# Streaming the first projections by feature chunk, and a new order of the recurrence's gates

## The diff under test

The modulation's rows for shift and scale, `in_small` and the recurrence's input weights are loaded chunk by chunk. Six banks (cq, ckr, lx0 to lx3) are opened by matmuls with zeros, and each chunk of h is added to all six as it becomes ready. The sums of squares of x are made over 256 columns in place of two. ScalarE takes over the copies of lx and kv, the first tap of the convolution and the squares of cq and ckr. lg0 to lg2 move ahead of qp, lg3 ahead of lr. On VectorE ada4's dots move from behind the recurrence to behind the convolution, and all eight recurrence gates move behind the normalization of q and k. On ScalarE the merge gates move between the decays.

```diff
@@ make_plan
-    pl = [("ss1", "D", []), ("ss1r", "D", []), ("cq", "D", []), ("ckr", "D", ["in_small"]), ("lx0", "D", []), ("sscq", "D", [])]
-    pl += [(f"lx{i}", "D", [f"in_lx{i // 2}"] if i % 2 else []) for i in range(1, 4)]
+    pl = [("ss1", "D", []), ("cq", "D", []), ("ckr", "D", ["in_small"])]
+    pl += [(f"lx{i}", "A", ["in_lxa", "in_lxb"] if i == 3 else []) for i in range(4)]
+    pl += [("lg0", "A", []), ("sscq", "D", []), ("lg1", "A", ["in_lg0"]), ("lg2", "A", [])]
     pl += [(f"qp{t}{i}", "A", []) for t in range(2) for i in range(2)]
-    pl += [(f"kv{t}{i}", "D", ["qkv"] if (t, i) == (1, 1) else []) for t in range(2) for i in range(2)]
+    pl += [(f"kv{t}{i}", "A", ["qkv"] if (t, i) == (1, 1) else []) for t in range(2) for i in range(2)]
+    pl += [("lg3", "A", ["in_lg1"])]
     pl += [(f"lr{i}", "A", ["gates"] if i == 7 else []) for i in range(8)]
-    pl += [(f"lg{i}", "A", [f"in_lg{i // 2}"] if i % 2 else []) for i in range(4)]
@@ SyncE
+        sp.dma_start(xT[:, :, :], g["xT"]).then_inc(x_in, 16)
...
+        for c in range(DC):
+            load_chunk(f"ada{c // 4}", c % 4, D, shift_loaded[c])
+            load_chunk(f"ada{2 + c // 4}", c % 4, D, scale_loaded[c])
+            load_chunk("in_small", c, A0, small_loaded[c])
+            load_chunk("in_lxa" if c < 4 else "in_lxb", c % 4, D, lx_loaded[c])
...
@@ TensorE
+        STREAMED = ("cq", "ckr", "lx0", "lx1", "lx2", "lx3")
+        opening = xT[:, 0:2, :].rearrange("p c t -> p (c t)")
         pe.wait_ge(zero_ready, 1)
+        pe.wait_ge(x_in, 16)
+        for name in STREAMED:
+            nc.tensor.matmul(begin(name)[:, :], zero, opening, start=True, stop=False)
         b = begin("ss1")
...
+        for k in range(DC):
+            if k % 2 == 0:
+                pe.wait_ge(square_ready, k // 2 + 1)
+            last = nc.tensor.matmul(b[:, 0:T], ones, sqx[:, k, :], start=(k == 0), stop=(k == DC - 1))
+        done(last)
+        keep_running("lg0", 5, opening)
+        w = slab3(DC, A0)(slot_view(SLOT[SLAB_AT["in_small"]]))
+        for k in range(DC):
+            end = k == DC - 1
+            pe.wait_ge(small_loaded[k], 16)
+            pe.wait_ge(h_ready, H_BASE[0] + k + 1)
+            for t in range(TT):
+                last = nc.tensor.matmul(bank("cq")[:, t * T:(t + 1) * T], w[:, k, t * P:(t + 1) * P], hT[:, k, :],
+                                        start=False, stop=end and t == 1)
...
+            pe.wait_ge(lx_loaded[k], 16)
+            for i in range(4):
+                for t in range(TT):
+                    f0 = (2 * i + t) * P
+                    last = nc.tensor.matmul(bank(f"lx{i}")[:, t * T:(t + 1) * T], w_lx[:, k, f0:f0 + P], hT[:, k, :],
+                                            start=False, stop=end and t == 1)
...
+        feature_pair("lg0", slab3(8, 512)(slab("in_lg0")), 0, hT, DC)
         b = begin("sscq")
@@ ScalarE
+        A(lsq[:, 2, :], take("ckr")[:, 0:T], ACT.Square).then_inc(lora_sq, 1)
+        wait_emptied(act, "cq")
+        A(lsq[:, 0:2, :], cq[:, :, :], ACT.Square).then_inc(lora_sq, 1)
+        act.wait_ge(lru_const, 2)
+        for i in range(4):
+            freed(A(lx[:, 2 * i:2 * i + 2, 3:3 + T], take(f"lx{i}")[:, :].rearrange("p (c t) -> p c t", c=2), ACT.Copy))
+            wait_emptied(act, f"lx{i}")
+            for c in (2 * i, 2 * i + 1):
+                A(xc[:, c, :], lx[:, c, 0:T], ACT.Identity, bias=C("conv_b", c), scale=C("conv_w", c)).then_inc(conv_first, 1)
+            if i == 0:
+                lora_root()
...
         for c in range(DC):
-            act.wait_ge(gate_val, c + 1)
             act.wait_ge(input_scale, c + 1)
             A(lxm[:, c, :], dec[:, c, :], ACT.Tanh, scale=small[:, 6, c:c + 1]).then_inc(decay_ready, 1)
             A(dec[:, c, :], dec[:, c, :], ACT.Exp, scale=small[:, 7, c:c + 1]).then_inc(decay_ready, 1)
+            if c % 2:
+                merge_gate(c // 2)
@@ VectorE
+        def chunk_dots(c):
...
+                V.tensor_tensor_reduce(out=w, in0=w, in1=crow[:, :], scale=1.0, scalar=0.0, op0=ALU.mult, op1=ALU.add,
+                                       accum_out=mod[:, 0, at:at + 1]).then_inc(piece_dots, 1)
+        def chunk_scaled(c):
...
+            V.scalar_tensor_tensor(out=hT[:, c, :], in0=xT[:, c, :], scalar=amul[:, 0, c:c + 1], in1=rst[:, 0:T],
+                                   op0=ALU.mult, op1=ALU.mult).then_inc(scaled_ready, 1)
+        chunk_dots(0)
+        stream_norm(0, "ss1", "n1")
+        chunk_scaled(0)
+        for c in range(1, 4):
+            start_chunk(c)
...
-            link(V.tensor_scalar(dst, lx[:, c, 0:T], C("conv_w", c), C("conv_b", c), ALU.mult, ALU.add))
+            dve.wait_ge(conv_first, c + 1)
...
+        for c in range(2, DC):
+            conv(c)
+        slab_dots("ada4")
...
-        for c in range(5):
-            recurrence_gate(c)
         qk_var("a", HD1, 0)
-        for c in range(5, DC):
-            recurrence_gate(c)
         inverse_root(NORMS["aqk"], 32)
         dve.wait_ge(trig_done, 2)
         for t in range(TT):
             qk_norm("a", HD1, 0, t, HV, 16, ...)
+        for c in range(DC):
+            wait_emptied(dve, f"lr{c}")
+            link(V.tensor_scalar(dec[:, c, :], dec[:, c, :], 1.0, None, ALU.add))
+            link(V.reciprocal(dec[:, c, :], dec[:, c, :]))
+            V.scalar_tensor_tensor(out=xc[:, c, :], in0=lxm[:, c, :], scalar=1.0, in1=xc[:, c, :], op0=ALU.add, op1=ALU.mult)\
+                .then_inc(input_scale, 1)
         for c in range(DC):
             dve.wait_ge(decay_ready, 2 * c + 2)
...
-        slab_dots("ada4")
```

More of the change, by code:

```diff
@@ L82, in wide @@
         return [(name, SLAB) for name in names]
-    out = wide("ada0", "ada1", "ada2", "ada3") + [("in_small", 8 * (QC + KVC + KRC))] + wide("in_lx0", "in_lx1")
-    out += [("qkv", 2560)] + [("gates", 2048)] + wide("in_lg0", "in_lg1", "in_mg0", "in_mg1")
-    out += wide("in_mg2", "in_mg3", "ada4", "ada5", "ada6", "o_lru0", "ada8", "ada7", "ada9", "w_out1", "o_lru1", "w_out0", "ada10", "o_attn",
+    out = wide("ada0", "ada2", "ada1", "ada3") + [("in_small", 8 * (QC + KVC + KRC))] + wide("in_lxa", "in_lxb")
+    out += wide("in_lg0") + [("qkv", 2560)] + [("gates", 2048)] + wide("in_lg1", "in_mg0", "in_mg1", "ada4")
+    out += wide("in_mg2", "in_mg3", "ada5", "ada6", "o_lru0", "ada8", "ada7", "ada9", "w_out1", "o_lru1", "w_out0", "ada10", "o_attn",
                 "ada11", "w_query0") + [("keys", 2048)]
@@ L106, in slab_of @@
         return block(a["w_in"][0], 0, A0)
+    if name in ("in_lxa", "in_lxb"):
+        half = slice(0, 4) if name == "in_lxa" else slice(4, 8)
+        return a["w_in"][0][:, A0:A0 + D].reshape(DC, P, D)[half].transpose(1, 0, 2).reshape(P, -1)
     if name == "qkv":
@@ L118, in slab_of @@
         return w.T.reshape(4, P, D).transpose(1, 0, 2).reshape(P, -1)
-    for prefix, key, base in (("in_lx", "w_in", A0), ("in_lg", "w_in", A0 + D),
+    for prefix, key, base in (("in_lg", "w_in", A0 + D),
                               ("in_mg", "w_in", A0 + 2 * D), ("o_lru", "w_o_lru", 0), ("w_out", "w_out", 0),
@@ L242, in bank_plan @@
         else:
-            banks.append(len(banks) % 8)
+            banks.append((len(banks) + 1) % 8)
     before, last = [], {}
@@ L361, in program @@
         slot_of[entry[0]] = n % NSLOT
+    slot_of.update({"ada0": 1, "ada2": 2, "ada1": 0, "ada3": 5, "in_small": 4, "in_lxa": NSLOT + 1, "in_lxb": NSLOT, "in_lg0": 3,
+                    "qkv": 1, "gates": 2, "in_lg1": 4, "in_mg0": 5, "in_mg1": 0, "in_mg2": 1, "in_mg3": 2})
     slot_of.update({"ada4": 3, "ada5": 4, "ada6": 5, "o_lru0": 3, "ada8": 0, "ada7": 4, "ada9": 5, "w_out1": 1, "o_lru1": 4, "w_out0": 0,
@@ L382, in program @@
     slab_done = {s: n for n, (_, _, done) in enumerate(PLAN) for s in done}
-    PIECED = [f"ada{i}" for i in range(4)]
+    CHUNKED = ["ada0", "ada2", "ada1", "ada3", "in_small", "in_lxa", "in_lxb"]
+    PIECE_DOTS = {"ada0": 7, "ada2": 8, "ada1": 15, "ada3": 16}
     loads_of_slot, slab_value = [0] * (NSLOT + 4), []
     for n in range(len(SL)):
-        if SL[n][0] not in PIECED + ["in_small"]:
+        if SL[n][0] not in CHUNKED:
             loads_of_slot[SLOT[n]] += 16
@@ L411, in static_block @@
         return slots, values
-    DOTTED = [f"ada{i}" for i in range(12)] + [f"bda{i}" for i in range(4, 12)]
+    DOTTED = [f"ada{i}" for i in range(4, 12)] + [f"bda{i}" for i in range(4, 12)]
     RING = ring_layout()
-    piece_loaded = [[sem(f"ada{i}_piece{q}_loaded") for q in range(4)] for i in range(len(PIECED))]
-    small_loaded = [sem(f"in_small_half{q}_loaded") for q in range(2)]
+    shift_loaded = [sem(f"shift_chunk{c}_loaded") for c in range(DC)]
+    scale_loaded = [sem(f"scale_chunk{c}_loaded") for c in range(DC)]
+    small_loaded = [sem(f"in_small_chunk{c}_loaded") for c in range(DC)]
+    lx_loaded = [sem(f"in_lx_chunk{c}_loaded") for c in range(DC)]
+    piece_dots = sem("chunk_dots_done")
     slab_loaded = [sem(f"slab{i}_loaded") for i in range(NSLOT + 4)]
```

(178 more changed lines are left out.)

49 lines of the change are left out of this document (12 added, 37 removed).

## The program it belongs to

```python
mod = silu(c) @ w_ada + b_ada
shift1, scale1, gate1, shift2, scale2, gate2 = split(mod, 6)
h = rms_norm(x, norm1_g) * (1 + scale1) + shift1
proj = h @ w_in
c_q, c_kv, k_rope, lru_x, lru_gate, merge_logits = split(proj, IN_SPLITS)
attn = mla_attention(c_q, c_kv, k_rope, ...)      # norms of c_q and c_kv, w_uq, w_ukv, norms of q and k, softmax
rec = rg_lru_branch(lru_x, lru_gate, ...)         # convolution of 4 taps, two sigmoid gates, a scan over tokens, GELU gate
g_attn, g_rec = split(sigmoid(merge_logits), 2)
y = g_attn * (attn @ w_o_attn) + g_rec * (rec @ w_o_lru)
x = x + gate1 * (y @ w_out)
...                                               # routed rows of 16,384 experts; then the second block with 32 experts
```

## Baseline

| what | value |
|---|---|
| time, median of 3 runs | 1613.74 us (1612.26 to 1614.27) |
| span of the profiled execution | 1611.3 us |
| TensorE matmuls busy | 1449.2 us (90%) |
| VectorE busy | 884.0 us (55%) |
| ScalarE busy | 484.9 us (30%) |
| TensorE busy, 0 to 40 us | 19.61 us |
| TensorE busy, 60 to 140 us | 80.0 us |
| VectorE busy, 60 to 140 us | 71.74 us |

### Profiler output for the unedited kernel

The page is one execution under the profiler, slowest core; times in us unless marked ns, Lnnn a source line. Parts: engine busy times, 40 slices in busy tenths (PEclk is TensorE's granted clock), DMA queues, the critical chain, the costliest instruction groups (busy, mean ns, idle before and its releaser), DMA issues.

```text
span 1611.3 us, 25623 instructions
## 1 busy us (share of the span) xinstructions
PE 1449.2 (90%) x10126; PEld 1180.8 (73%) x10126; DVE 884.0 (55%) x2305; ACT 484.9 (30%) x1293; POOL 297.2 (18%) x277
## 2 busy tenths in 40 slices
PE   4999999998888888988888899999999999988887
PEld 3888999998888888888878748888755555444444
DVE  6688878787777777777775537522442111111112
ACT  2053312554444444444443412110311111111111
POOL 0000012444444444444434200000000000000000
PEclk9999999999999999999989999999999999999999
DMA  9665977999999999999999977566579999999997
GB/s 382 257 261 216 364 269 296 421 419 421 420 420 418 417 421 416 418 419 418 417 419 416 396 311 314 205 260 266 209 313 433 427 432 433 430 425 435 430 430 319
DMA packets 60868, 595.94 MB, mean 370 GB/s; under 512 B 6880, under 2 KB 7392, under 8 KB 12896
## 3 DMA queue, kind: packets, MB, share of 16 engines
q1 hardware_dynamic: 21456, 317.21, 47.7%
q0 software_dynamic: 39312, 277.37, 41.7%
HBM read 593.50 MB, written 1.05 MB: 369 GB/s over the span
## 4 chain that ended last, share of the span: by engine, by line
PE 59%; DMA 25%; DVE 11%; issue 2%; ACT 2%; POOL 1%; SPq 0%; DVEq 0%; POOLq 0%; ACTq 0%
PE bank L1035 14%; PE bank L727 13%; DMA weight_slabs<-in_w_moe 11%; DMA weight_slabs<-in_expert_uv,work 10%; PE bank L1205 5%; PE bank L1178 4%; PE bank L930 3%; PE bank L1089 3%; DVE weight_slabs L2091 2%; PE bank L1233 2%; DMA gathered_rows<-in_expert_uv,work 2%; PE bank L753 2%; DMA weight_slabs<-in_slabs 2%; DVE gathered_rows L2091 1%; PE bank L957 1%
## 5 line engine op out<-in xcount | busy, mean ns | idle before, releaser
L1035 PE MATMUL bank<-work,gathered_rows 128*128 128x128 f32 x2048 | 265.8, 289 | 44.9 <-ACT work L1480 44.9
L1035 PEld LDWEIGHTS bank<-work,gathered_rows 128*128 128x128 f32 x2048 | 258.8, 204 | 53.7 <-ACT work L1480 49.8
L1035 PE MATMUL bank<-work,weight_slabs 128*128 128x128 f32 x2048 | 257.6, 283 | 34.2 <-ACT work L1480 34.1
L1035 PEld LDWEIGHTS bank<-work,weight_slabs 128*128 128x128 f32 x2048 | 249.6, 199 | 42.3 <-ACT work L1480 40.4
L727 PE MATMUL bank<-hT,weight_slabs 128*128 128x256 f32 x928 | 205.5, 382 | 0.0
L2091 DVE CUSTOM_DVE_ANT_0 weight_slabs<-weight_slabs,work 128x1024 f32<-128x1024 f32 x128 | 155.5, 1224 | 84.4 <-DMA weight_slabs<-in_expert_uv,work 81.6
L727 PEld LDWEIGHTS bank<-hT,weight_slabs 128*128 128x128 f32 x928 | 176.6, 191 | 26.8 <-issue 2.8
L2091 DVE CUSTOM_DVE_ANT_0 gathered_rows<-gathered_rows,work 128x1024 f32<-128x1024 f32 x128 | 155.2, 1223 | 74.3 <-DMA gathered_rows<-in_expert_uv,work 71.5
L1575 POOL DMA_INDIRECT weight_slabs<-in_expert_uv,work x128 | 149.3, 1167 | 161.5 <-PE bank L1035 156.0
L1575 POOL DMA_INDIRECT gathered_rows<-in_expert_uv,work x128 | 138.5, 1082 | 216.2 <-PE bank L1035 180.1
L2299 DVE COPY work<-bank 128x512 f32<-128x512 f32 x32 | 22.1, 691 | 246.6 <-PE bank L1166 246.6
(11 more groups left out here) (378 smaller groups left out, 1784.8 us busy)
## 6 DMA issues: line engine op xcount, KB each, us to landing
weight_slabs<-in_slabs SPq DMA_DIRECT2D x46, 2048.0 KB, 9.5
weight_slabs<-in_w_moe SPq DMA_DIRECT2D x20, 4096.0 KB, 29.2
weight_slabs<-in_w_moe SPq DMA_DIRECT2D x25, 2048.0 KB, 25.4
gathered_rows<-in_w_moe SPq DMA_DIRECT2D x9, 4096.0 KB, 34.2
dots_ring<-in_w_moe SPq DMA_DIRECT2D x10, 2048.0 KB, 31.8
weight_slabs<-in_slabs SPq DMA_DIRECT2D x16, 512.0 KB, 12.5
dots_ring<-in_slabs POOLq DMA_DIRECT2D x16, 512.0 KB, 8.4
gathered_rows<-in_w_moe SPq DMA_DIRECT2D x2, 2048.0 KB, 17.8
```

What stands on the lines that cost most here:

```text
L1035: ins = nc.tensor.matmul(ps[2 * t + c // 4][:, (c % 4) * P:(c % 4 + 1) * P], row_at[k][:, D + c * P:D + (c + 1) * P], diag[:, k, :], start ...
```

## Timing with the edit

The edit cost 0.75% of the run time.

The changed kernel takes 1626.62 us (median of 4 runs, 1624.61 to 1627.49), the kernel before 1613.0 us beside it. The ratio is 1.0075, 95% interval 1.0061 to 1.0088. The profiled execution of the changed kernel is the fastest of its four (1624.61 us), so the two traces lie 11.3 us apart where the medians lie 13.6 apart.

The account below looks back on a forecast made before the run. TensorE and VectorE were taken as balanced, with VectorE's list ending later: sums near 64 us plus about 92 give 156 instead of 150.1, 1.5 given back, perhaps as much taken. Forecast 1618 us, slower by about 4; 1607 to 1625 in eight of ten.

Parts of the forecast that it names:

- The six sums: First sums on TensorE, cq among them: forecast to close near 64 us, where the old order closed them near 80.
- a lower clock behind the idle: TensorE after idling ahead of the attention: a lower clock may take as much as the 1.5 us given back.
- VectorE's list after the sums close: VectorE ahead of the attention, recurrence gates behind q and k's normalization: about 92 us, ending near 156 instead of 150.1.
- the sum of squares: VectorE's wait for the squares of cq, summed behind a 6.9 us gate product: idle about 8 us.
- the squares of q and k: A further VectorE wait ahead of the attention, put at 3 us, eating part of the work ScalarE takes off it.
- The stream's start: First chunk ready on TensorE near 24 us, after x, opening, sums of squares, root and first scaled chunk.
- The eight chunks: Streamed stage on TensorE: eleven products of 0.43 us and two small ones per chunk, 40 us for eight.
- the early transposes: The attention's transposes, done early while TensorE idles after its merge products near 136 us, give back 1.5 us.
- The strongest way to the other side: Opening costs half, VectorE's waits overlap, attention starts 6 us earlier: 1607.5 us; faster by over 0.2% had chance 0.24.

## Afterwards

### Why the prediction had the direction and the cause, and too small a size

The forecast was 1618 us, slower by about 4, in a range of 1607 to 1625. Measured: 1626.62, slower by 13.6. The path was right: VectorE's list, not TensorE's, sets when the attention starts. Three sizes failed. The six sums were to close near 64 us and closed at 67.76; a lower clock behind the idle was put at up to 1.5 us and cost 2.6; and the terms summed to a loss of 5.9 us, of which only 4 went into the forecast.

**The main cause.** The change let TensorE start earlier and made VectorE finish later, and the attention needs both. Each engine works through its own list in order; VectorE's copies of the first transposes stand behind the whole recurrence. The change closes all six first sums together, cq among them, so VectorE gets cq at 63.47 instead of 55.77 us, and then waits 10.74 us for a sum of squares that TensorE makes behind a gate product. ScalarE took work off it (busy 76.6 us from cq to the copies, 84.9 before), but with the waits that stretch took 96.0 us instead of 94.4, so the copies could start only at 159.43, where VectorE had been ready for them at 150.2. TensorE is through with the transposes at 143.3 and stands still for 19.03 us until VectorE has copied them; the first scores start 7.5 us later than before, and the attention then runs 2.6 us longer on a lower clock: 10.1 us at its end, 11.3 at the end of the profiled executions. That VectorE's list is what TensorE waits for is shown by taking work away: with VectorE's eight reciprocals (1.79 us each, 14.3 in all) replaced by a tanh form, and the merge gates behind the root, the kernel took 1612.02 us beside 1614.22 for the kernel before, 14.7 us under the changed kernel, and the gap shrank from 19.03 to 4.74 us. How the 9.2 us by which the list ends later divide, 7.7 for the late cq and 1.5 for the longer stretch behind it, is read from the two traces; no run closes cq early and leaves the rest as it is. The Trainium skill, PSUM — Partial Sum Buffer, section Engine vs sequencer instructions, says that VectorE's and ScalarE's queues are strictly first in, first out; the trace agrees, with the copies at 159.43 us though their data had been ready since 143.3.

**Step by step.**

- *VectorE's list after the sums close, put at 92 us: right.* It took 91.7 us (67.76 to 159.43), with the waits where the forecast put them: 10.74 us for the sum of squares (I put 8), 2.72 for the squares of q and k (I put 3). ScalarE did take work off VectorE, 8.3 us from the copy of cq to the attention's copies, and the waits ate it.
- *The six sums close near 64 us: mis-sized, they closed at 67.76.* The stream's start was put at 24 and was 25.96: x came at 8.06, not 7, the square root's chain took a little more, and the terms as written add up to 24.5. The eight chunks were put at 40 us and took 41.8 (25.96 to 67.76, 5.2 each); the eleven products of a chunk took 4.83 us instead of 4.73 and the two small ones of the key's rotary part 0.36, where the 40 us left 0.27. This term carries over in full: with the opening zeros moved behind the sums of squares of x the stream started 6.1 us earlier, the first scores 6.1 us earlier, and the kernel took 1620.43 us, 6.6 less by its ratio.
- *A lower clock "may take as much" as the 1.5 us that the early transposes give back: too small.* The granted clock was 0.50 in the gap and 0.62 from 160 to 170 us, and the attention took 60.61 us instead of 58.03. With matmuls of zeros in the gap, enough to leave 1.00 us of it, the clock was 1.00 and the attention took 58.06 us.
- *The sum and the stated time differed.* The terms as written had VectorE done 5.9 us later (156 for 150.1), 1.5 us given back by transposes that are done early and as much taken by the clock, so 5.9 in all; the time given was only 4 later, without a reason. Measured were 9.2 us later (159.43 for 150.2), 1.7 given back (the first scores start 7.5 later) and 2.6 taken, 10.1 in all at the attention's end.
- *The strongest way to the other side, 1607.5 us, needed a cheap opening and overlapping waits.* The opening cost 8.32 us, as assumed, and the waits didn't overlap. Taking away the longest one didn't help either: with the sums of squares ahead of the gate product the wait fell from 10.74 to 3.83 us, but the kernel took 1625.13 us, because VectorE then waited 3.86 us for the load of ada4's weights and 1.34 for TensorE's late kv. With kv moved ahead as well it took 1622.54.

**What stays open.** About 3.5 us of the 13.6: the trace accounts for 10.1 at the attention's end, the profiled executions lie 11.3 apart at their ends and the medians 13.6. Behind the attention the projection took between 7.38 and 10.32 us in the traces of these kernels, with a lower granted clock where it was longer, and the three executions of the changed kernel that have no trace had a mean granted clock of 0.968 where the profiled one had 0.970; that this makes up the rest is not shown. Nor was the kernel before run with the tanh form, so the 1612.02 us doesn't say what the streaming alone is worth.

### What to carry to other kernels

Where two engines are tied in front of a common point, an earlier start of one is worth nothing until the other's list is counted from the moment its first input arrives: write both lists out, with their waits, and forecast by the later one. Streaming several sums side by side makes them all close together at the end, so the one that a long chain hangs on closes later than it did when it came first. And put the number that the sum gives: a sum that says six should not be written down as four.

### What the runs showed of the hardware that I had not expected

- Once TensorE had waited, the size of the gap hardly mattered: with 19.03, 17.25, 16.07, 4.74 and 3.59 us of waiting in front of the first scores, the attention took 60.61, 61.00, 60.45, 60.46 and 60.68 us; with 1.00 and 0.73 us it took 58.06 and 58.03. A gap filled almost to the end won nothing.
- The same opening of six zero matmuls took 8.32, 6.94, 7.34, 7.76, 8.46 and 7.48 us in six executions whose lists are the same up to there, and all that follows moved with it. In the changed kernel the first five of its twelve records took 4.60 us and the other seven about 3.7. The Trainium skill, TensorE: Matmul & The Clock Gate, section What's actually happening, says that TensorE starts on half its clock and that the number of slow matmuls at the start varies from run to run; the traces agree in the 1.5 us between the longest and the shortest opening, though the profile's granted clock reads 1.00 there and does not show it. Single executions of two such kernels should be compared by what happens behind the start.
